# A hybrid decoder step: order of the even mixer's projection tiles and attention, pairing of heads in the odd attention, place of the router loads, identity matmuls on TensorE

### Which function is being tuned?

```python
def even_mixer(x, w_in, ...):
    proj = x @ w_in                        # xr 512 | yg 512 | q 512 | k 128 | v 128 columns
    xc = causal_conv(xr_full, conv_w, conv_b)
    h = rg_lru(xc, h0, ...)                # sigmoid gates, a = exp(-8 r softplus(-lam)), scan over time
    a_out = h * gelu(yg)
    o = banded_attention(q, k, v) * sigmoid(lse - sink)     # 8 heads, window 128, ALiBi
    return concat(a_out, o) @ w_out
def odd_mixer(x, w_in, w_out, past):       # groups (window, dilation) = (128,1), (512,4), (2048,16)
    o, lse = attention of each group       # 8 heads; prompt, and samples over their caches
    return (sum over g of softmax(lse)[g] * o[g]) @ w_out
def moe_ffn(x, ...):                       # 64 experts, sigmoid scores, 4 of 8 groups, top 8, one shared expert
    return routed + shared
x = post_norm(x, even_mixer(x));  x = post_norm(x, moe_ffn(x))
x = post_norm(x, odd_mixer(x));   x = post_norm(x, moe_ffn(x))
```

### Which lines change?

The columns of the even input weights are put in order on the host (q, k, v first), so that a ring slot is one transfer. TensorE computes tiles 0 to 5 (q, k, v), begins the attention, and takes the eight other tiles in halves, one half in each of the 16 units; convolutions, gates and decay go between the units on VectorE and ScalarE, and what remains of the recurrence goes behind the attention, while the output projection begins with its four attention blocks (j = 4 to 7). The odd attention takes the two heads of a pair together, with their score matmuls alternating between the two halves of the rows; the copy of the new keys of the samples moves to another buffer and no longer waits for the stores of the keys. Router weights are requested ahead of the next expert weights. Identity matmuls, whose results are not used, stand where TensorE waits for the norms and before the last scatter of each expert loop. A memset of VectorE that the first loads wait for moves ahead of its wait for constants, and the gates' arithmetic moves behind the shared expert's multiplication.

```diff
+def even_columns():
+    q = [D + ((n % 2) * 4 + n // 2) * HD + d for n in range(NH) for d in range(HD)]
+    return q + [n for n in range(D + 512, D + 768)] + [n for n in range(D)]
...
-        n_dma = [{0: 1, 1: 9, 2: 1, 3: 3, 4: 3, 5: 3},
+        n_dma = [{0: 1, 1: 1, 2: 1, 3: 3, 4: 3, 5: 3},
...
+        IDLE = {0: (6, (3, 15, 13)), 1: (7, (15, 12, 5)), 2: (6, (3, 15, 13))}
+        def keep_busy(pe, bank, n):
+            for _ in range(n):
+                pe.matmul(ps[:, bank, 0:P], ident, ident, start=True, stop=True)
         def xt_pe(pe, turn):
...
+                    bank, counts = IDLE[turn - 1]
+                    keep_busy(pe, bank, counts[t])
                     wait_residual(pe, turn - 1, t)
...
+        def ev_lru_end_dve(v, scan_input, scan, gated):
+            scan_input(3); scan(0); scan(1); gated(0); scan(2); gated(1); scan(3); gated(2); gated(3)
...
+        def ev_lru_end_act(act):
+            for j in range(LRU_TILES):          # Sqrt of each tile, then the gelu of each tile
...
+            also = {1: lambda: keys(0), 2: lambda: keys(1), 4: scores, 8: turn, 11: lambda: ev_gate_pe(pe), 12: values}
+            return {n: with_half_tile(n, also.get(n)) for n in range(16)}
...
+            return {2: both(lambda: keys(0), lambda: conv(0)), 3: lambda: keys(1), 4: lambda: conv(1), 5: maxima,
+                    6: lambda: conv(2), 7: normalise, 8: lambda: conv(3), 13: both(outputs, lambda: scan_input(0)),
+                    14: lambda: scan_input(1), 15: lambda: scan_input(2)}
...
         def out_proj_pe(pe):
+            tokens(0, range(4, 8))
+            tokens(1, range(4, 8))
+            samples(range(4, 8))
+            ev_states_pe(pe)
+            tokens(0, range(4)).then_inc(s_f, 1)
+            tokens(1, range(4)).then_inc(s_f, 1)
+            samples(range(4)).then_inc(s_f, 1)
...
                 down_pe(pe, L, n, q, it, True)
+                keep_busy(pe, WORK, 11)
                 scatter_pe(pe, L, n, q, True)
...
-        kns = W[:, 0:384].rearrange("p (g i n) -> p g i n", g=3, i=4)
+        kns = gbf[:, 12 * P:15 * P].rearrange("p (g i n) -> p g i n", g=3, i=4)
...
             def pause(n):
-                if n < 15:
-                    scores(n + 1)
-                weights_t(n)
-                if n:
+                if n % 2 == 0:
+                    weights_t(n)
+                    weights_t(n + 1)
+                    if n:
+                        turn(n // 2 - 1)
+                else:
+                    if n < 15:
+                        scores(n // 2 + 1)
                     values(n - 1)
+                    values(n)
...
                 for g in range(3):
+                    for s in range(2):
+                        rows = slice(HD * s, HD * s + HD)
+                        ins = pe.matmul(unit_scores(2 * block + s)[:, g * nk:(g + 1) * nk],
+                                        OD["q"][rows, g, i, qb * P:(qb + 1) * P], OD["k"][rows, g, i, 0:nk],
...
-            pool.wait_ge(s_kst[0], 16 * 12)
...
-        even = Prompt(0, 1, 4, EV["s"], ...
+        even = Prompt(0, 1, 3, EV["s"], ...
...
             expert(0, 0, 0, True)
+            sp.wait_ge(s_otc, 2)
+            sp.wait_ge(s_mix[0], 8)
+            router(0)
             expert(0, 0, 1, True)
-            sp.wait_ge(s_f, 3)
-            sp.wait_ge(s_sout, OUT0)
-            router(0)
...
+            sp.wait_ge(s_o1, 2)
+            router(1)
             load(1, 15, glu(slot_of(15), ...))
             expert(1, 0, 0, True)
             expert(1, 0, 1, True)
-            sp.wait_ge(s_f, 9)
-            router(1)
...
         def _(v):
+            v.memset(x_tok[:, 2, :], 0.0).then_inc(s_pad, 1)
             v.wait_ge(s_const, 32)
...
-            v.memset(x_tok[:, 2, :], 0.0).then_inc(s_pad, 1)
...
                 moe_shared_dve(v, L)
+                moe_gates_dve(v, L)
...
         def _(pe):
-            ev_proj_pe(pe, range(10))
-            ev_gate_pe(pe)
-            ev_proj_pe(pe, range(10, 14))
+            for k in range(6):
+                ev_tile_pe(pe, k)
             ev_kvt_pe(pe)
             prompt_pe(pe, even, ev_dec_pe(pe))
```

More of the change, by code:

```diff
@@ L434, in build, with ev_tile_pe @@
         s_sout = sem("s_sout")
-        q0, k0, v0 = D, D + 512, D + 640
-        ACT_TILES, DVE_TILES = range(4, 14), range(4)
+        TILE_XR, TILE_GEL, EV_TILES = 6, 10, 14
         def copied_value(k):
[L440 to L454, removed]
+            if TILE_XR <= k < TILE_GEL:
+                return s_ep_copied[1], k - TILE_XR + 1
+            return s_ep_copied[0], k + 1 if k < TILE_XR else k - 3
+        def ev_tile_pe(pe, k, chunks=range(NC)):
+            m = k // 6
+            w = wait_slot(pe, 0, m)
+            w = w[:, 0:NC * min(768, EV_COLS - 768 * m)].rearrange("p (c n) -> p c n", c=NC)
+            if 0 in chunks:
+                if k >= 2:
+                    pe.wait_ge(*copied_value(k - 2))
+                if k >= 12:
+                    pe.wait_ge(s_gate_act, k - 5)
+            for c in chunks:
+                ins = pe.matmul(ps[:, 4 + k % 2, 0:NT], w[:, c, k * P - 768 * m:(k + 1) * P - 768 * m], xT[:, c, 0:NT],
+                                start=c == 0, stop=c == NC - 1)
+            if NC - 1 in chunks:
                 ins.then_inc(s_ep, 1)
@@ L463, in ev_xr_dst, with ev_tile_act, ev_prepare_dve @@
             return EV["xr"][:, j, CONVW - 1:CONVW - 1 + NPR], samp
[L465 to L477, removed]
+        decay = EV["decay"]
+        def ev_tile_act(act, k):
+            act.wait_ge(s_ep, k + 1)
+            src = ps[:, 4 + k % 2, 0:NT]
+            if k >= TILE_GEL:
+                dst = EV["gel"][:, k - TILE_GEL, :]
+            else:
+                dst = EV["q"][:, k, :] if k < 4 else EV["kv"][:, k - 4, :]
+            act.activation(dst, src, ACT.Copy).then_inc(s_ep_copied[0], 1)
         lru = {}
-        def ev_proj_dve(v):
+        def ev_prepare_dve(v):
             ch = lru["chain"] = Chain(v, s_lru)
@@ L530, in ev_lru_dve, with conv @@
             xr, xc = EV["xr"], EV["xc"]
+            def conv(j):
+                k = TILE_XR + j
+                v.wait_ge(s_ep, k + 1)
+                prompt, samp = ev_xr_dst(j)
+                ch(v.tensor_copy(prompt, ps[:, 4 + k % 2, 0:NPR]))
+                v.tensor_copy(samp[:, :, CONVW - 1:SEQ_S],
+                              ps[:, 4 + k % 2, NPR:NT].rearrange("p (b s) -> p b s", s=TS)).then_inc(s_ep_copied[1], 1)
+                v.wait_ge(s_ep_copied[1], j + 1)
+                ch(v.tensor_scalar(xc[:, j, :], xr[:, j, 0:CW], st[:, j, 32:33], st[:, j, 36:37], ALU.mult, ALU.add))
+                for tap in range(1, CONVW):
+                    ch(v.scalar_tensor_tensor(out=xc[:, j, :], in0=xr[:, j, tap:tap + CW],
+                                              scalar=st[:, j, 32 + tap:33 + tap], in1=xc[:, j, :],
+                                              op0=ALU.mult, op1=ALU.add))
+                v.sem_inc(s_conv, 1)
             def scan_input(j):
-                v.wait_ge(s_lru_act, 1 + LRU_TILES + j + 1)
+                v.wait_ge(s_lru_act, 1 + 2 * j + 2)
                 aa, rg, ig = decay[:, j], EV["rg"][:, j, :], EV["ig"][:, j, :]
@@ L559, in scan @@
                 ch(v.tensor_tensor(dst[:, NB - 1], xc[:, j, last:last + TS], g3[:, NB - 1], ALU.mult))
[L561 to L565, removed]
+                v.sem_inc(s_aout, 1)
+            return conv, scan_input, scan, gated
+        def ev_lru_end_dve(v, scan_input, scan, gated):
+            ch, xr, xc = lru["chain"], EV["xr"], EV["xc"]
+            scan_input(3)
+            scan(0)
+            scan(1)
+            gated(0)
+            scan(2)
+            gated(1)
+            scan(3)
+            gated(2)
+            gated(3)
             stc = EV["stc"]
@@ L586, in ev_lru_act, with ev_decay_act @@
                 dst = EV["ig"] if n % 2 else EV["rg"]
-                act.activation(dst[:, j, :], ps[:, GATE_BANKS[n % 4], 0:CW], ACT.Sigmoid,
+                act.activation(dst[:, j, :], ps[:, 4 + n % 2, 0:CW], ACT.Sigmoid,
                                bias=st[:, j, 37 + n % 2:38 + n % 2]).then_inc(s_gate_act, 1)
+        def ev_decay_act(act, j):
+            sp = EV["sp"]
             act.wait_ge(s_gate_act, 8)
             act.wait_ge(s_xr, 2)
[L591 to L599, removed]
+            act.activation(decay[:, j], EV["rg"][:, j, :], ACT.Exp, scale=sp[:, 7, j:j + 1]).then_inc(s_lru_act, 1)
+            act.wait_ge(s_lru_act, 1 + 2 * j + 1)
+            act.activation(EV["rg"][:, j, :], EV["rg"][:, j, :], ACT.Tanh,
+                           scale=sp[:, 6, j:j + 1]).then_inc(s_lru_act, 1)
+        def ev_lru_end_act(act):
             for j in range(LRU_TILES):
@@ L664, in scores @@
             def scores(self, n, width):
-                first = n % self.depth * (4 // self.depth)
-                return ps[:, first:first + 4 // self.depth, :].rearrange("p b n -> p (b n)")[:, 0:width]
```

(130 more changed lines are left out.)

79 lines of the change are left out of this document (32 added, 47 removed).

### What does the profiler show before the change?

The page is one execution under the profiler, slowest core; times in us unless marked ns, Lnnn a source line. Parts: engine busy times, 40 slices in busy tenths (PEclk is TensorE's granted clock), DMA queues, the critical chain, the costliest instruction groups (busy, mean ns, idle before and its releaser), DMA issues.

```text
span 1750.7 us, 29069 instructions
## 1 busy us (share of the span) xinstructions
PE 1633.3 (93%) x11306; PEld 887.9 (51%) x11306; DVE 485.6 (28%) x1292; ACT 439.7 (25%) x847; POOL 268.6 (15%) x689
## 2 busy tenths in 40 slices
PE   7879699999999999998999778699999999999996
PEld 5655444545454545446577565354444445454542
DVE  4342512222222222223022323342222221222224
ACT  1421512222222222222022222332222222222223
POOL 0000322111111212100021200042212121211110
PEclk9958899999999999998999979889999999999999
DMA  9872469999999999949995967619999999999990
GB/s 275 265 258 74 175 278 379 359 369 359 364 364 359 369 353 377 351 153 375 324 382 194 335 255 266 250 78 382 371 359 370 358 371 357 369 360 365 363 363 30
DMA packets 114178, 540.79 MB, mean 309 GB/s; under 512 B 19093, under 2 KB 22933, under 8 KB 79956
## 3 DMA queue, kind: packets, MB, share of 16 engines
q1 hardware_dynamic: 110864, 481.67, 71.6%
q0 software_dynamic: 3200, 58.41, 9.6%
q10 hardware_dynamic: 68, 0.08, 0.0%
HBM read 535.69 MB, written 59.58 MB: 340 GB/s over the span
## 4 chain that ended last, share of the span: by engine, by line
PE 88%; DVE 5%; DMA 4%; ACT 1%; issue 1%; SPq 0%; DVEq 0%; PEldq 0%
PE ps L1279 25%; PE ps L1299 13%; PE ps L1254 12%; PE ps L1309 10%; PE ps L1563 6%; PE ps L454 3%; PE ps L1569 2%; DMA ring<-in_cache_dil_kv 2%; PE ps L978 2%; DMA arena<-in_router_bias 2%; PE ps L1316 2%; PE ps L1809 2%; PE ps L1825 1%; PE ps L1264 1%; PE ps L1287 1%
## 5 line engine op out<-in xcount | busy, mean ns | idle before, releaser
L1279 PE MATMUL ps<-ring,arena 128*64 128x512 f32 x2048 | 450.4, 592 | 1.6 <-ACT arena L1366 1.6
L1279 PEld LDWEIGHTS ps<-ring,arena 128*64 128x64 f32 x2048 | 148.0, 137 | 291.9 <-issue 290.2
L1299 PE MATMUL ps<-ring,arena 128*64 128x512 f32 x1024 | 233.9, 598 | 0.9 <-ACT arena L1371 0.9
L1254 PE MATMUL ps<-arena 128*128 128x128 bf16 (+1 forms) x3584 | 223.4, 219 | 1.9 <-issue 1.1
L1254 PEld LDWEIGHTS ps<-arena 128*128 128x128 bf16 (+1 forms) x3584 | 207.2, 98 | 18.6 <-issue 17.9
L1309 PE MATMUL ps<-arena 128*128 128x512 bf16 x768 | 178.6, 382 | 5.6 <-DVE arena L1437 5.6
L1366 ACT ACTIVATE arena<-ps 128x512 f32<-128x512 f32 x128 | 76.4, 597 | 359.5 <-PE ps L1254 359.5
L1242 POOL TENSOR_SCALAR arena<-arena 128x64 bf16<-128x64 f32 x384 | 159.6, 441 | 14.0 <-POOLq L1239 14.0
L1234 POOL COPY arena<-misc 128x64 f32 x64 | 15.2, 238 | 847.4 <-POOLq L1231 847.4
L1309 PEld LDWEIGHTS ps<-arena 128*128 128x128 bf16 x768 | 70.2, 98 | 134.2 <-issue 52.0
L1413 DVE CAST arena<-ps 128x256 bf16<-128x256 f32 x64 | 27.1, 424 | 390.8 <-PE ps L1264 390.8
(11 more groups left out here) (319 smaller groups left out, 1349.7 us busy)
## 6 DMA issues: line engine op xcount, KB each, us to landing
ring<-in_w_exp_gate SPq DMA_DIRECT2D x128, 1024.0 KB, 8.0
ring<-in_w_exp_up SPq DMA_DIRECT2D x128, 1024.0 KB, 10.0
ring<-in_w_exp_down SPq DMA_DIRECT2D x128, 1024.0 KB, 7.1
out_dil_kv_sample<-in_cache_dil_kv POOLq DMA_DIRECT2D x8, 4080.0 KB, 34.8
ring<-in_w_in_odd SPq DMA_DIRECT2D x6, 3072.0 KB, 22.4
out_dil_kv_sample<-in_cache_dil_kv POOLq DMA_DIRECT2D x8, 2032.0 KB, 34.9
ring<-in_cache_dil_kv SPq DMA_DIRECT2D x4, 2048.0 KB, 32.3
ring<-in_cache_dil_kv SPq DMA_DIRECT2D x32, 256.0 KB, 9.1
```

Source lines behind the costliest of these rows:

```text
L1254: ins = pe.matmul(ps[:, TOK_A + hf, (c % 4) * P:(c % 4 + 1) * P], lhs, pm[0:m, q, k // 3, :], start=k == 0, stop=k == 6)
L1279: ins = pe.matmul(ps[64 * u:64 * u + CAP, WORK, :], MO["xg"][:, c, u * CAP:(u + 1) * CAP], w[:, c], start=c == 0, stop=c == NC - 1)
L1299: ins = pe.matmul(ps[64 * u:64 * u + CAP, TOK_A + hf, :], MO["hT"][:, j, 64 * u:64 * u + CAP], w[:, j, hf * BANK:(hf + 1) * BANK], start=j ...
```

### How long did it take before?

| | |
|---|---|
| time, median of 3 (lowest, highest) | 1753.27 us (1752.38, 1753.95) |
| the profiled execution's own time | 1752.5 us |
| its span | 1750.7 us |
| TensorE busy | 1633.3 us, 93% |
| VectorE, ScalarE, GpSimd busy | 485.6, 439.7, 268.6 us |
| chain that ended last, by engine | TensorE 88%, VectorE 5%, DMA 4%, ScalarE 1%, issue 1% |
| DMA | 540.79 MB, mean 309 GB/s |

### What happened to the run time?

The kernel now needs 2.4% less time.

The changed kernel took 1710.76 us (median of 4, 1709.90 to 1715.04) beside 1753.61 us before: a ratio of 0.9758, 95% interval 0.9737 to 0.9779, or 42.9 us less. The profiled execution was the longest of the four, 1715.04 us with a span of 1713.2 us; a second profile of the same kernel, from a later measurement in which it took 1710.73 us (1709.14 to 1712.42), has a span of 1709.0 us.

The account below looks back on a forecast made before the run. TensorE was taken as on the chain for 88% of the span, with the expert loops left as they are. Terms 29 + 3 + 9 + 6 + 3 = 50 us, discounted to 46, gave 1707 us, range 1692 to 1726.

Parts of the forecast that it names:

- the even mixer: Even mixer, q, k and v first: output projection begins near 111 us instead of 142; gain 29 us.
- the 65 us allowed: Even mixer's 16 units: 34 us of tiles, some 26 us of attention and gates, 65 us allowed as VectorE carries convolutions.
- the recurrence's end: Behind the even attention: about 13 us, hidden behind the first half of the 33 us output projection; 2 us charged.
- The forecast's other way: Even mixer: units wait every turn, attention ends no earlier, recurrence lies bare, norms' transposes delayed: 1760 us; slower given 0.03.
- The router: Router's weights in two layers: they hold TensorE for 10.7 us, most of which goes; gain 9 us.
- The identity matmuls: After three norms, perhaps 2 us each, and a little before the last scatters; gain 6 us in all.
- The odd attention: Odd mixer's scores, 13 us, perhaps halved in pairs; cache transfer behind may swallow part; gain 3 us.
- The first load: Kernel start: first weight load starts at 6.59 us only because of the memset; earlier, gain 3 us.

Follow-up runs that it names:

- half-filled kernel: Changed kernel plus identity matmuls in the even mixer's TensorE waits, about half as many as in the 17.4 us filling: 1702.74 us, ratio 0.9742.

### Why was the prediction nearly right in sum and wrong in its largest term?

1707 us were forecast, 1710.76 us came, and the way was right. But the sum held by luck, since two errors cancelled: the even mixer was forecast at 29 us and gave 13, and a part that was left out gave 12.

**The main cause.** Outside the expert loops TensorE did the same work in less time, since its clock fell less often and the odd attention's scores ran in pairs. Up to the first gather of experts the mean granted clock went from 0.82 to 0.93, between the two loops from 0.91 to 0.95. TensorE was busy for 1633.3 of 1750.7 us before and for 1627.5 of 1709.0 in a second profile of the changed kernel, and 28.2 us of the latter are identity matmuls. So its own work takes 34 us less, of which the scores make 9.8 (19.9 us before, 10.1 now). The time beside its own work, idle or filled with identity matmuls, shrank by 8 us only.

With one part undone at a time the kernel took 13.2 us more (the old even mixer), 12.0 us more (the gates' arithmetic ahead of the shared multiplication), 10.9 us more (the router's weights requested late), 5.2 us more (no identity matmuls) and 5.0 us more (odd heads one by one). Together that is 46.3 us for a gain of 42.9. They were measured on different chips, the last two are near the noise, and some of it counts twice: the router's matmuls turn slow both without the early request and without the identity matmuls.

**The even mixer: the step that failed.** The forecast counted 34 us for eight projection tiles and 26 us for attention and gates, all at full clock, and allowed 65 us for the 16 units of attention with half a tile in each. They took 83.5 us in one profile and 86.7 in another. The work itself was sized about right: with identity matmuls in the waits the units took 77.3 us at a clock of 0.96, TensorE was busy for 74.0 of them, and 8.8 of these were identity matmuls, which leaves 65 us of its own work beside the 60 counted. What the 65 us allowed lacked is what lay between: TensorE was idle for 11.2 us of the 83.5 (83.50 - 72.33), mostly in waits of 0.6 to 1.6 us on ScalarE's exponentials and VectorE's scaling, and after two of these waits the clock fell to 0.50, at which half a tile takes 4.05 us instead of 2.16. A mean clock of 0.88 makes some 10 us of full clock lost (0.12 x 83.5, an estimate that counts idle time too). Filling the waits with identity matmuls that about end with them (the kernel then took 1702.7 us) lifted the clock to 0.96, and the units took 6.2 us less than in the second profile. The two half tiles, the values and the transposes that had been slow behind two of the waits make 4.8 us of that (10.2 us, now 5.5). Filling with 17.4 us of identity matmuls held the clock too and gave nothing (1709.7 us); by the trace they ran past the waits. So the half clock behind short waits is shown, and its price is some 5 to 6 us of the 16 that are missing; six profiles of the unfilled mixer spread over 8 us, so the size is less firm than the mechanism. That the waits themselves are most of the rest is read from the trace and was not taken apart further. That the recurrence's end would hide behind the output projection was right: that stage took 33.5 us instead of 32.8, where 2 us had been charged. The forecast's other way, units that wait at every turn until attention ends no earlier than before (1760 us), did not come: the units waited, but the output projection began at 129 to 133 us instead of 142.

The Trainium skill describes a case of this kind, in "TensorE: Matmul & The Clock Gate", section "HAM oscillation", as matmul groups that start slow again after each wait, in a kernel that waits for DMA for some 3 to 5 us each time. The traces agree that the work behind a wait can be slow, with 4.05 us against 2.16 for the same half tile, but they differ in two points: waits of 0.72 and 1.62 us in a row were enough here, and not each wait did it, since behind one of 1.51 us in the same profile the half tile took 2.16 us.

**The gates: left out.** The prediction had no term for VectorE doing the gates' arithmetic behind the shared expert's multiplication. In the kernel before, TensorE waited 2.5 us for that multiplication in each layer, and the down projection behind it then took 6.4 and 6.7 us instead of 3.65:

```profile
218.21 6.38 PE L1076 MATMUL ps<-ring,arena 128*128 128x512 f32 x8 [2.52 <-DVE arena L1174]
```

Both are gone with the new order, and undoing it alone cost 12.0 us.

**The router.** For requesting its weights earlier 9 us were forecast; with the request late again the kernel took 10.9 us more. The wait of 10.7 us was the larger part: the router's matmuls now begin 3.5 and 4.3 us sooner after the output projection. The forecast left out the other part, the clock: the matmuls behind the wait took 6.8 and 7.5 us where they take 5.35 now, for which the identity matmuls are needed too (6.95 and 8.10 us without them).

**The identity matmuls.** 6 us were forecast, and without them the kernel took 5.2 us more, which is within the noise of the ratios but has its place in the traces: they make the first norm 0.9 us longer and the third 0.8 us shorter, and the router's matmuls (1.6 and 2.8 us), the first odd tiles (1.5 us) and the last scatter of the first loop (1.4 us) shorter. Not all of it reaches the end, since behind the router's matmuls TensorE then waits longer for VectorE.

**The odd attention.** For the scores in pairs 3 us were forecast, with a discount for the cache transfer behind them; with the old odd attention the kernel took 5.0 us more, in part perhaps for the earlier copy of the new keys, which was undone with it. The scores of two heads take 1.57 us where those of one took 1.56: half, as assumed. The transfer's end moved along: TensorE took up the third part of the caches at 985.2 us instead of 987.7. "TensorEngine Tiling (Array Packing)" of the Trainium skill, section "Theoretical Speedup", gives up to twofold for a contraction of at most 64 rows; this trace has it in full for the scores.

**The first load.** 3 us were forecast, 0.1 to 0.4 came. The weights were requested at 3.12 us instead of 6.59, but the first tile starts at 17.17 us instead of 17.59, and TensorE still waits 2.1 us for them. The transfers asked for at the same time took longer (the sample tokens 6.7 us from request to landing instead of 2.2), so the memset was not what set the end. That they share the bandwidth is the likely reading; the memset was not undone alone.

### What carries over to other kernels?

Where TensorE is set to alternate with engines that feed it, charge two prices for a wait: the wait, and the slow matmuls that may follow it, and look for the second in the granted clock of the trace's stretches. Identity matmuls gave something here where they about ended with what is awaited, and nothing where they ran past it, so size them from the trace's own durations and look where they end. A reorder on a slower engine that puts the result TensorE waits for first can be worth as much as a rebuilt stage: read every line of a diff against the waits of the profile, not only those that its title names.

### What was not expected of the hardware?

The same even mixer took between 107.2 and 115.4 us in profiles of kernels that do not differ in it, with mean granted clocks from 0.91 to 0.84. Where in time the clock falls is not the same from run to run: behind the wait of 1.62 us ahead of the second query block's values the half tile took 4.05 us in five of six profiles and 2.11 in the sixth. A single trace of this stage can be off by several per cent. The granted clock also fell while the records show no idle time. TensorE of the changed kernel, second profile, in the samples' values (32 columns a matmul):

```profile
111.28 0.41 PE L923 MATMUL ps<-arena,gb 128*128 128x32 f32 x2
111.62 0.40 PE L924 MATMUL ps<-arena 32*128 32x32 f32 x2
111.95 0.59 PE L923 MATMUL ps<-arena,gb 128*128 128x32 f32 x2
112.48 0.63 PE L924 MATMUL ps<-arena 32*128 32x32 f32 x2
```

```profile
109.00:113.00 4.00, 4.00 (x23) 3.54 (x22) 0.00 (x0) 0.17 (x1) 0.00 (x0) 0.88 1.00 418
113.00:117.00 4.00, 4.00 (x14) 3.17 (x14) 2.44 (x11) 0.38 (x1) 0.00 (x0) 0.50 0.61 223
```

TensorE is busy for all 4.00 us of both stretches, and the same matmul goes from 0.40 to 0.63 us in the middle of a row of its like. It happened at this place in the half-filled kernel as well (0.86 from 101 to 109 us, 0.71 from 109 to 117). What would prevent it was not tried.
